# Split fp32r products replaced by single plain fp32 matmuls, with a ring of eight weight buffers

### What does this kernel compute?

```python
def expert_block(args):
    hb, ib, gb = args
    u = jnp.take(w_u, ib, axis=0)
    a = jnp.einsum('td,tkd->tk', hb, u)
    c = gb * jax.nn.gelu(a)
    vv = jnp.take(w_v, ib, axis=0)
    return jnp.einsum('tk,tkd->td', c, vv)
```

### What does the change do?

All splits go: `raw` becomes a ring of eight items that TensorE reads directly, and each three fp32r matmuls become one matmul of plain fp32 operands. `hT` and the expert coefficients are kept once, in fp32. ScalarE and VectorE no longer have work for every item, so they wait only for the data of their own steps. The row gather on GpSimd goes; all 256 tokens are dense, so the columns of an activation matmul grow from 192 to 256, the second tile of tokens takes full coefficients, and the gates take 32 steps. The core of the diff:

```diff
-RAW = 4
+RING = 8
-SG = 64
-SD = S - SG
...
-    hT = sb("hT", [P, KC, 2, S], F32R)
-    w_lo = sb("w_lo", [P, RAW, 2048], F32R)
-    w_hi = sb("w_hi", [P, RAW, 2048], F32R)
+    hT = sb("hT", [P, KC, S])
+    raw = sb("raw", [P, RING, 2048])
...
-                            pe.matmul(o, hi, wh, start=(j + k == 0), stop=False)
-                            pe.matmul(o, hi, wl, start=False, stop=False)
-                            mm = pe.matmul(o, lo, wh, start=False, stop=(j == 3 and k == 3))
+                            mm = pe.matmul(ps[:, 2 * par + t, 0:width], g.rows[:, c, t * P:(t + 1) * P], w,
+                                           start=(j + k == 0), stop=(j == 3 and k == 3))
...
-        def activations(i, s, q):
-            pe.wait_ge(lo_done, 4 * i + (u_first[q] + s + 1))
-            pe.wait_ge(sums_done, 4 * i + (q * QTR + s + 1))
-            both_parts = ps[:, s % 2, 0:2 * SD].rearrange("p (n t) -> p n t", n=2)
-            for k0 in range(0, KC, 2):
-                for k in (k0, k0 + 1):
-                    pe.matmul(both_parts, hi_e[:, e % 3, k * P:(k + 1) * P], hT[:, k, :, 0:SD], start=(k == 0),
-                              stop=False, skip_group_check=True)
-                for k in (k0, k0 + 1):
-                    mm = pe.matmul(ps[:, s % 2, 0:SD], lo_e[:, e % 5, k * P:(k + 1) * P], hT_hi[:, k, 0:SD],
-                                   start=False, stop=(k == KC - 1), skip_group_check=True)
+        def activations(m, q):
+            n, a = u_first[q] + m, QTR * q + m
+            arrived(n)
+            if a >= 2:
+                pe.wait_ge(gelu_done, a - 1)
+            for k in range(KC):
+                mm = pe.matmul(ps[:, a % 2, 0:S], raw[:, n % RING, k * P:(k + 1) * P], hT[:, k], start=(k == 0),
+                               stop=(k == KC - 1))
...
-                if b < 4:
-                    ch, cl = C[s][:, 0:P], C[s][:, S:S + P]
-                    pe.matmul(o, ch, wh, start=begins, stop=False, skip_group_check=True)
-                    pe.matmul(o, ch, wl, start=False, stop=False, skip_group_check=True)
-                    mm = pe.matmul(o, cl, wh, start=False, stop=ends_, skip_group_check=True)
-                else:
-                    c2 = C[s][:, P:S]
-                    pe.matmul(o, c2, wh, start=begins, stop=False, skip_group_check=True)
-                    mm = pe.matmul(o, c2, wl, start=False, stop=ends_, skip_group_check=True)
+                mm = pe.matmul(ps[:, b, :], CTS[q % 2][:, m, b // 4 * P:(b // 4 + 1) * P],
+                               raw[:, n % RING, b % 4 * 512:(b % 4 + 1) * 512], start=first and b in fresh, stop=ends_,
+                               skip_group_check=True)
...
-        def split(q, s, size):
-            dve.wait_ge(hi_done, 4 * q + (s + 1))
...
-        def rows():
-            dve.wait_ge(h_in, 16)
...
+        for m in range(QTR):
+            activations(m, 0)
+            if m == AT_KEYS:
+                pe.wait_ge(keyed, 1)
+                turn(plan["keys"])
+        for m in range(QTR):
+            activations(m, 1)
+            dense(m)
```

More of the change, by code:

```diff
@@ L155, in W @@
         return v
-    landed = [sem(f"landed{s}") for s in range(RAW)]
-    hi_done = sem("hi_done")
-    lo_done = sem("lo_done")
+    landed = [sem(f"landed{s}") for s in range(RING)]
     item_used = sem("item_used")
@@ L233, in build_in @@
     dve_out = sem("dve_out")
-    mix_hi = sem("mix_hi")
+    mix_act = sem("mix_act")
     mix_ready = sem("mix_ready")
-    mix_lo = sem("mix_lo")
+    mix_dve = sem("mix_dve")
+    windowed = sem("windowed")
+    scored = sem("scored")
+    raised = sem("raised")
+    keyed = sem("keyed")
     gelu_done = sem("gelu_done")
-    sums_done = sem("sums_done")
     cmp_ready = sem("cmp_ready")
@@ L270, in __init__ @@
             self.step, self.order = step, order
-            self.hi, self.lo, self.norm = rows[:, :, 0], rows[:, :, 1], norm
+            self.rows, self.norm = rows, norm
             self.first = len(items) // 4
@@ L387, in build_in, with __init__ @@
     END_BANKS = (4, 5, 6, 7, 0, 1, 2, 3)
-    c_first = [QTR * q for q in range(PARTS)]
     turn_counts = [(0, 0)]
     class Turn:
-        def __init__(self, blocks, split=False, dve_only=False):
-            self.first, self.blocks, self.split = len(turn_counts) - 1, blocks, split
+        def __init__(self, blocks, rows=False, dve_only=False):
+            self.first, self.blocks, self.rows = len(turn_counts) - 1, blocks, rows
             for b, (_, outs) in enumerate(blocks):
@@ L402, in __init__ @@
                 n = len(outs)
-                if split:
-                    turn_counts.append((a + n, d + n))
-                elif (self.first + b) % 2 == 0 and not dve_only:
+                if (self.first + b) % 2 == 0 and not dve_only:
                     turn_counts.append((a + n, d))
@@ L576, in build_in @@
     STEPS = S // TG
[L577 to L581, removed]
+    CTS = [W(QTR * S * q, QTR, S) for q in range(2)]
+    E1T, E2T, GT = W(28928, S), W(29184, S), W(29440, S)
     def WB(off, *shape):
@@ L587, in build_in @@
     TP = TG // 2
[L588 to L594, removed]
+    hot_r = WB(18432, 2, TP, P, 2).rearrange("p (b u r j) -> p b u r j", b=2, u=TP, j=2)
+    hot_e = WB(19456, 2, TP, E1, 2).rearrange("p (b u e j) -> p b u e j", b=2, u=TP, j=2)
+    hot_g = WB(20480, 2, TP, 3, E1, 2).rearrange("p (b u n e j) -> p b u n e j", b=2, u=TP, n=3, j=2)
+    GATES = WB(23552, S // 2, 3, 2).rearrange("p (u n j) -> p u n j", n=3, j=2)
+    E1B, E2B = [WB(23936 + 128 * k, S // 2, 2).rearrange("p (u j) -> p u j", j=2) for k in range(2)]
+    IOTA_B = WB(24192, P, 2).rearrange("p (r j) -> p r j", j=2)
+    REST = W(24320, 2, S)
     KEPT = PARTS - 1
     PIECES = 8
[L597 to L598 removed]
+    STAGE = W(24832, 2, KEPT * QTR * TG)
+    GBUF = W(16384, STEPS, QTR, TG)
     gates_kept = nc.dram_tensor("gates_kept", (P, KEPT, STEPS, QTR * TG), F32, kind="Internal").ap()
[L601 to L606, removed]
     PQT = W(0, KC, S)
@@ L671, in _ @@
             for m in range(QTR):
[L672 to L676, removed]
+                e = n_static + QTR * n + m
+                sp.wait_ge(item_used, e - RING + 1)
+                sp.dma_start(raw[:, e % RING], of[q * QTR + m]).then_inc(landed[e % RING], 16)
+        for i, t in enumerate((1, 0)):
+            sp.wait_ge(dve_out, i + 1)
             sp.dma_start(out[0, t * P:(t + 1) * P, 1024:2048], x[:, t, 1024:2048]).then_inc(out_done, 16)
@@ L805, in turn_pair, with arrived @@
             turns[name][1] += 1
-        def gemm(g, side=None, turned=None, turning=None):
-            n_full = sum(w == g.step for w in g.widths)
-            def group(i, q, width, turned=None, turning=None, order=(0, 1, 2, 3)):
-                par = (g.first + q) % 2
-                for j in range(4):
[L814 to L818, removed]
-                    else:
-                        pe.wait_ge(lo_done, 4 * i + (4 * g.first + j + 1))
-                    n = 4 * g.first + j
+        def arrived(n):
+            pe.wait_ge(landed[n % RING], 16 * (n // RING) + 16)
@@ new lines, in rows_turned @@
+        def rows_turned(T, blocks):
+            a, d = turn_counts[T.first + blocks]
+            pe.wait_ge(turn_act, a)
+            pe.wait_ge(turn_dve, d)
+        def gemm(g, side=None, turned=None, turning=None):
+            for i, width in enumerate(g.widths):
+                if g.dve0 + i - 1 > 0:
+                    if not g.adds:
+                        pe.wait_ge(evac_act, g.act0 + i - 1)
+                    pe.wait_ge(evac_dve, g.dve0 + i - 1)
+                par = (g.first + i) % 2
+                for j in range(4):
+                    n = 4 * (g.first + i) + j
+                    if turned and i == 0:
+                        rows_turned(plan[turned], 2 * j + 2)
+                    arrived(n)
@@ L834, in group @@
                     mm.then_inc(item_used, 1)
-                    if turned and (j == 0 or turned == "mem0" and j == 1):
+                    if turned and i == 0 and (j == 0 or turned == "mem0" and j == 1):
                         turn_pair(turned)
-                    if turning and j in turning[1]:
+                    if turning and i == len(g.widths) - 1 and j in turning[1]:
                         turn_pair(turning[0])
                     if side is not None:
-                        st.side(side, 4 * (g.first + i) + j)
@@ L843, in emptied @@
-            def emptied(i):
-                if not isinstance(i, int) or g.dve0 + i - 1 > 0:
-                    if not g.adds:
-                        pe.wait_ge(evac_act, i + (g.act0 - 1))
-                    pe.wait_ge(evac_dve, i + (g.dve0 - 1))
-            pairs = n_full // 2 if n_full >= 4 and side is None and not turned and not turning else 0
-            if pairs:
-                first = 0
-                if g.dve0 < 3:
-                    first = 1
-                    for i in range(2):
-                        emptied(i)
```

(218 more changed lines are left out.)

594 lines of the change are left out of this document (96 added, 498 removed).

### Where does the old version spend its time?

The page is one execution under the profiler, slowest core; times in us unless marked ns, Lnnn a source line. Parts: engine busy times, 40 slices in busy tenths (PEclk is TensorE's granted clock), DMA queues, the critical chain, the costliest instruction groups (busy, mean ns, idle before and its releaser), DMA issues.

```text
span 2785.3 us, 36660 instructions
## 1 busy us (share of the span) xinstructions
PE 2719.7 (98%) x15058; PEld 2387.1 (86%) x15058; DVE 2115.7 (76%) x2745; ACT 1318.9 (47%) x1495; POOL 218.8 (8%) x141
## 2 busy tenths in 40 slices
PE   8999999999999999999999999999999999999998
PEld 7888888789888888888889999998799879998886
DVE  5656777665668754555567899978989898999898
ACT  5544464554344543344653444554444444444444
POOL 0000000000000000000000000001211111113352
PEclk9999999999999999999999999999999999999999
DMA  7555554254545355544545666679999999999996
GB/s 266 182 206 174 186 189 162 86 184 166 181 157 188 128 185 181 186 151 182 177 144 184 231 214 233 242 255 385 400 374 383 386 402 374 382 368 398 401 398 281
DMA packets 113110, 693.09 MB, mean 249 GB/s; under 512 B 12904, under 2 KB 25952, under 8 KB 34416
## 3 DMA queue, kind: packets, MB, share of 16 engines
q1 hardware_dynamic: 73152, 522.03, 50.9%
q0 software_dynamic: 18832, 136.88, 12.3%
q10 hardware_dynamic: 20960, 31.84, 3.1%
HBM read 676.45 MB, written 13.63 MB: 248 GB/s over the span
## 4 chain that ended last, share of the span: by engine, by line
PE 65%; DVE 12%; ACT 3%; DMA 2%; issue 1%; ACTq 0%; DVEq 0%
PE ps L1344 7%; PE ps L831 6%; PE ps L833 6%; PE ps L832 6%; DVE lo_e L2293 6%; PE ps L1347 4%; PE ps L1384 4%; PE ps L1385 3%; PE ps L1386 3%; PE ps L1390 3%; PE ps L1389 3%; PE ps L891 3%; PE ps L893 3%; PE ps L892 3%; ACT hi_e L1483 2%; PE ps L919 1%
## 5 line engine op out<-in xcount | busy, mean ns | idle before, releaser
L2296 DVE TENSOR_TENSOR w_lo<-raw,w_hi 128x2048 fp32r<-128x2048 f32 (+3 forms) x243 | 539.3, 2228 | 287.2 <-ACT w_hi L1486 280.8
L1483 ACT ACTIVATE hi_e<-raw_e 128x2048 fp32r<-128x2048 f32 x256 | 489.4, 1913 | 325.7 <-DMA raw_e<-in_w_v 188.3
L2293 DVE TENSOR_TENSOR lo_e<-raw_e,hi_e 128x2048 fp32r<-128x2048 f32 x256 | 586.8, 2292 | 62.0 <-ACT hi_e L1483 59.3
L1486 ACT ACTIVATE w_hi<-raw 128x2048 fp32r<-128x2048 f32 (+3 forms) x243 | 451.1, 1867 | 293.4 <-DMA raw<-in_w_in_2.0 79.1
L1344 PE MATMUL ps<-hT,hi_e 128*128 128x384 f32 x2048 | 552.9, 351 | 9.6 <-DVE lo_e L2293 6.4
L831 PE MATMUL ps<-w_hi,hT 128*128 128x512 f32 (+3 forms) x1280 | 495.1, 387 | 9.5 <-DVE w_lo L2296 6.2
L833 PE MATMUL ps<-w_hi,hT 128*128 128x512 f32 (+3 forms) x1280 | 487.6, 381 | 0.0
L832 PE MATMUL ps<-w_lo,hT 128*128 128x512 f32 (+3 forms) x1280 | 487.0, 380 | 0.0
L1347 PEld LDWEIGHTS ps<-hT,lo_e 128*128 128x128 f32 x2048 | 370.5, 188 | 0.0
L1347 PE MATMUL ps<-hT,lo_e 128*128 128x192 f32 x2048 | 370.2, 262 | 0.0
L1344 PEld LDWEIGHTS ps<-hT,hi_e 128*128 128x128 f32 x2048 | 310.1, 191 | 13.9 <-DVE lo_e L2293 9.7
(11 more groups left out here) (371 smaller groups left out, 4290.5 us busy)
## 6 DMA issues: line engine op xcount, KB each, us to landing
raw_e<-in_w_u_t SPq DMA_DIRECT2D x128, 1024.0 KB, 6.1
raw_e<-in_w_v SPq DMA_DIRECT2D x128, 1024.0 KB, 9.4
raw<-in_w_in_2.0 SPq DMA_DIRECT2D x32, 1024.0 KB, 4.8
raw<-in_odd_w.0 SPq DMA_DIRECT2D x20, 1024.0 KB, 4.8
raw<-in_even_w.3608 SPq DMA_DIRECT2D x16, 1024.0 KB, 4.8
raw<-in_w_out.0 SPq DMA_DIRECT2D x16, 1024.0 KB, 4.9
raw<-in_w_out.1 SPq DMA_DIRECT2D x16, 1024.0 KB, 4.9
raw<-in_w_out_2.0 SPq DMA_DIRECT2D x16, 1024.0 KB, 4.8
```

The lines of the kernel that those rows point to most:

```text
L1483: act.activation(hi_e[:, e % 3], raw_e[:, e % 5], ACT.Copy).then_inc(hi_done, 1)
L1486: act.activation(w_hi[:, s, 0:size], raw[:, s, 0:size], ACT.Copy).then_inc(hi_done, 1)
L2293: dve.tensor_tensor(lo_e[:, e % 5], raw_e[:, e % 5], hi_e[:, e % 3].bitcast(F32), ALU.subtract).then_inc(lo_done, 1)
L2296: dve.tensor_tensor(w_lo[:, s, 0:size], raw[:, s, 0:size], w_hi[:, s, 0:size].bitcast(F32), ALU.subtract).then_inc(lo_done, 1)
```

### How long did it take before?

| what | value |
|---|---|
| median of 3 runs | 2785.73 us (2784.95 to 2785.98) |
| span of the profiled execution | 2785.3 us |
| TensorE matmul busy | 2719.7 us (98%), 15058 records |
| VectorE busy | 2115.7 us (76%) |
| ScalarE busy | 1318.9 us (47%) |
| moved from and to HBM | 693.09 MB, mean 249 GB/s; about 380 to 400 GB/s in the last third |
| chain that ended last | PE 65%, DVE 12%, ACT 3%, DMA 2% |

### What was expected?

TensorE, busy 98% of the span, was taken to bound the kernel where the change acts. Dense stage 1845, expert items 1769, gate steps 60, turns and final norm 20 sum to 3694 us; predicted 3690 us, range 3635 to 3765.

### Faster or slower?

The kernel now needs 31.3% more time.

The kernel takes 3659.09 us after the change (median of 4 runs, 3657.56 to 3660.64) against 2785.86 us before (2784.95 to 2788.74): a ratio of 1.3133, 95% interval 1.3114 to 1.3152. The forecast was 3690 us, between 3635 and 3765.

A forecast was written before the change was run, and what follows sets the result against it.

The forecast's parts named there:

- the sign of the forecast: Whole kernel: slower after the change, chance 0.97; faster 0.02; within 0.2% 0.01.
- The rival that was named: Plain matmuls of 512 columns cost only 0.43 us, an item 3.5 us, total about 2250 us; faster had chance 0.02.
- The dense projections: Dense stage: items go from 5.45 to 6.9 us, +335 us, less perhaps 30 us of waits, ending at 1845 us.
- 256 expert items: Expert layer: activation and output items at about 6.9 us each make 1769 us, against about 1236 us before.
- the gates: Expert layer: the 32 gate steps add some 60 us of bf16 matmuls.
- turns and end: Turns between quarters of the expert layer and the final norm: about 20 us.
- these 30 us: Dense stage: waits for splits and attention steps on VectorE and ScalarE shrink by perhaps 30 us.
- That the freed engines would buy little: Whole kernel: removed splits, gathers and transfers lie on engines that then wait for TensorE; the ring stays full.

### Why was the prediction right?

**The main cause.** Plain fp32 costs TensorE more than the fp32r matmuls that it replaces, and TensorE was already the engine that ends last. In the kernel before, an fp32r matmul of 512 columns started every 0.227 us, three of them 0.68 us; in the kernel after, a plain one takes 0.859 us (219.97 us for 256 of them), 1.26 times as long. With this exchange alone put into the kernel before, with all its splits, gathered rows and pacing by items left in place, the time went from 2785.65 to 3447.0 us: 661 of the 873 us.

Not every product lost the same quarter. The dense projections, with three for one throughout, grew by 309 us. An output item of the experts had made its 8 products with 20 fp32r matmuls, since the 64 dense tokens of the second tile had their high and low coefficients side by side in one operand; it went from 4.54 to 6.87 us, 298 us for 128 items. An activation item of 192 tokens went from 4.58 to 5.21 us, 81 us for 128. These make 688 us; of the 27 us too many, 16 are idle time of TensorE in the expert layer that went with the exchange (17.2 us before, 1.4 after it), and the rest is not traced.

**The second cause.** The remaining 212 us (3659 less 3447) come with the 64 tokens that moved from the gather to TensorE, less a little that the freed engines give back. Cut to 192 tokens, the other 64 left out of the expert layer, the changed kernel took 3472.28 us, 187 us less, and 42 us of output items had grown in that run for a reason of its own (7.20 us instead of 6.87 each). So the 64 tokens cost 229 us: 128 activation items of 6.91 instead of 5.21 us, and 8 gate steps of 1.38 us. What the removed splits, gathers and pacing gave back is then about 17 us (212 - 229), of which the dense projections show 11 (the stage ended at 1838 us instead of 1849).

**The price was read from a row of the kernel before.** The forecast took 0.43 us for a plain matmul of 256 columns from the pool mixer, whose 16 matmuls took 6.91 us, and doubled it for 512 columns. Measured: 0.432 and 0.859 us. The doubling went beyond that row, though the kernel before had a row for it as well: at its end the plain matmuls that join the two groups of tokens, 512 columns each, start 0.86 us apart (start us, us, what):

```profile
2770.60 1.02 PE L1427 MATMUL ps<-x,work 128*128 128x512 f32 x2
2771.46 1.02 PE L1428 MATMUL ps<-gaps,work 128*128 128x512 f32 x2
```

The step that mattered was to count matmuls in the code beside records in the trace: 32 records for 16 matmuls. Taking a record for a matmul would have halved the price and turned the sign of the forecast. The rival that was named, a matmul of 512 columns for the 0.43 us of 256, would have made 3.5 us of an output item; the measured 6.87 us rules it out. Its 2250 us in all was not worked out right: activation items, at 256 columns, would have kept their 6.9 us, and the forecast's own terms then give about 2450 us (1046 dense, 884 and 443 for the experts, 80 for the rest).

The Trainium skill, "FP8 and Floating Point Precision", section "TensorE Precision Notes", says that true FP32 takes "4 passes through PE array". The traces come near that and stay a little under it: 0.859 us is 3.8 times the 0.227 us of an fp32r matmul, and when the same matmuls read only the upper halves as bf16, eight of them took 1.99 us, the tail of the last included, instead of 6.87. Why it is 3.8 and not 4 stays open.

**The sum.** The dense projections were put at 1845 us and ended at 1838; 256 expert items at 1769 us and took 1764 (4 x 220 for outputs and 4 x 221 for activations); the gates at 60 us and took 44 (32 steps of 1.38 us, on the chain as 24 records each); turns and end at 20 us and took about 13 (3658.8 less the rest). The excess of the forecast over the profiled span, 35 us, is spread over these terms, and none was wrong in kind. Within the dense stage two misses partly cancelled: TensorE's busy time grew by 318 us where 335 were forecast, and its idle time shrank by 20 where 30 were. The gate price, these 30 us and the 20 us of turns and end had no row behind them in the forecast; the prices of the items had.

**That the freed engines would buy little** held, and the reason given held: they now wait for TensorE. VectorE's work fell by 1491 us and ScalarE's by 970, and the idle time of TensorE in the dense projections fell from 40.8 us (1540 - 1499.25) to 28.8 us with plain fp32 alone put into the kernel before and to 20.7 us in the kernel after (1838 - 1817.31). The forecast took the expert stage of the kernel before for held up by splits, transfers and gathered rows. It hardly was: at the rates of its own matmuls it comes to 1200 us (128 items of 4.58 us, 128 of 4.54, 24 gate steps of 1.38), of the 1236 that it took. The deeper ring gave nothing: with four buffers the time was 3659.1 us. An item is used for 6.9 us and lands in about 5, and TensorE waited for no weight item.

**The relief of the other engines went unused.** With the matmuls of the changed kernel on the upper halves of the words alone, as bf16, the lower halves left out of the products, the time was 1535.24 us, with the transfers at 415 GB/s through the last stage: without the splits, the data paths could feed a much faster TensorE. The change paid for this freedom with the one resource that had none to spare.

### What carries over to other kernels?

Before trading several cheap matmuls for one of a costlier format, read both prices from rows of the same trace, start to start, and count the matmuls of a line in the code beside its records, for a plain fp32 matmul left two here. Count them at every site: the output items here had 20 fp32r matmuls for 8 products, not 24, and so lost the most. When TensorE is busy 98% of the span and the chain is mostly its own, work taken from the other engines can buy little beyond TensorE's idle time (66 us of 2785 here, and about 17 were gained), and what a product costs more is paid nearly in full. Work that a slow path did beside the bottleneck, such as the gathered rows of 64 tokens, becomes cost when it is moved onto the bottleneck (here 229 us).

### What did the runs show that was not expected?

- A change of the width of the stationary operand cost about 0.17 us each time: output items of four matmuls with 128 columns of weights and four with 64 took 7.20 us, those with 128 throughout 6.87. At the change, the load of the next weights came 0.95 us after the last, where loads otherwise follow every 0.43 us, and then two came at once. Half the weight columns for half the matmuls were thus dearer than all of them throughout. The order of widths was not varied by itself, so what holds the load back stays open.
- With the matmuls on the upper halves of the words alone the kernel took 1535.24 us, under the 1700 to 1950 expected. Items came every 2.6 us in the last stage, as expected, at 415 GB/s, where 381 GB/s had been the rate of the kernel before; so the estimate put too much on what comes ahead of that stage, with its attention and gate steps, which took 1020 us.
